# The opening of a fused two-block kernel: the first four weight strips in quarters among the modulation's tiles, and a new order of small work before and after the first columns

**Trace summary.** How to read it: one execution, slowest core, us unless ns; L and a number is a source line. 1 busy time by engine, 2 the same in 40 slices (tenths; PEclk the granted TensorE clock), 3 DMA queues, 4 the chain that set the end, 5 groups by cost and what they waited for, 6 DMA issues and landing times.

```text
span 1737.2 us, 23483 instructions
## 1 busy us (share of the span) xinstructions
PE 1700.1 (98%) x8326; PEld 1389.6 (80%) x8326; DVE 1090.9 (63%) x1923; ACT 636.6 (37%) x934; POOL 66.8 (4%) x56
## 2 busy tenths in 40 slices
PE   7899999999999989999999999999999999999998
PEld 5688888887878858887888888888867888888887
DVE  4778578555745786559969973569685453434353
ACT  4321222234246563344222334442475342323231
POOL 0000000011000000200000000200001100000002
PEclk9999999999999999999999999999999999999999
DMA  9866666332423202537666532445201233333321
GB/s 321 247 210 194 183 203 195 114 99 85 118 70 97 85 1 73 163 104 215 196 204 192 172 99 78 138 140 128 66 1 38 68 113 97 97 97 97 96 85 49
DMA packets 357710, 218.42 MB, mean 126 GB/s; under 512 B 8544, under 2 KB 355716, under 8 KB 357636
## 3 DMA queue, kind: packets, MB, share of 16 engines
q1 hardware_dynamic: 357404, 217.37, 42.9%
q10 hardware_dynamic: 232, 0.09, 0.0%
HBM read 215.34 MB, written 2.11 MB: 125 GB/s over the span
## 4 chain that ended last, share of the span: by engine, by line
PE 91%; DVE 4%; SPq 1%; ACT 1%; issue 1%; DMA 1%; DVEq 0%; ACTq 0%
PE bank L699 26%; PE bank L701 26%; PE bank L700 26%; PE bank L740 1%; PE bank L741 1%; PE bank L744 1%; PE bank L868 1%; PE bank L857 1%; PE bank L787 1%; SPq L560 1%; PE bank L928 1%; DMA PBUF<-in_w_ada 1%; PE bank L1089 1%; PE bank L902 1%; DVE STAT L1714 1%
## 5 line engine op out<-in xcount | busy, mean ns | idle before, releaser
L699 PE MATMUL bank<-H_HI,W_HI 128*128 128x512 f32 x1292 | 504.3, 390 | 6.5 <-DVE W_LO L1552 3.0
L701 PE MATMUL bank<-H_HI,W_LO 128*128 128x512 f32 x1292 | 502.7, 389 | 0.0
L700 PE MATMUL bank<-H_LO,W_HI 128*128 128x512 f32 x1292 | 502.7, 389 | 0.0
L1198 ACT ACTIVATE W_HI<-RAW 128x1024 fp32r<-128x1024 f32 x278 | 292.3, 1055 | 475.6 <-PE bank L701 453.0
L1552 DVE TENSOR_TENSOR W_LO<-RAW,W_HI 128x1024 fp32r<-128x1024 f32 x278 | 340.9, 1226 | 87.6 <-ACT W_HI L1198 78.3
L699 PEld LDWEIGHTS bank<-H_HI,W_HI 128*128 128x128 f32 x1292 | 242.5, 188 | 60.4 <-issue 4.0
L699 PE MATMUL bank<-A_HI,W_HI 128*128 128x512 f32 x736 | 287.1, 390 | 0.0
L701 PE MATMUL bank<-A_HI,W_LO 128*128 128x512 f32 x736 | 286.4, 389 | 0.0
L700 PE MATMUL bank<-A_LO,W_HI 128*128 128x512 f32 x736 | 286.3, 389 | 0.0
L700 PEld LDWEIGHTS bank<-H_LO,W_HI 128*128 128x128 f32 x1292 | 242.6, 188 | 50.3 <-issue 0.2
L701 PEld LDWEIGHTS bank<-H_HI,W_LO 128*128 128x128 f32 x1292 | 242.5, 188 | 50.2
(11 more groups left out here) (295 smaller groups left out, 1515.8 us busy)
## 6 DMA issues: line engine op xcount, KB each, us to landing
RAW<-in_ffn_w SPq DMA_DIRECT2D x116, 512.0 KB, 4.9
GBUF<-in_w_ada SPq DMA_DIRECT2D x32, 1024.0 KB, 7.0
RAW<-in_mlp_w SPq DMA_DIRECT2D x64, 512.0 KB, 3.8
RAW<-in_w_in SPq DMA_DIRECT2D x57, 512.0 KB, 3.9
GBUF<-in_ada_w SPq DMA_DIRECT2D x24, 1024.0 KB, 7.3
RAW<-in_w_out SPq DMA_DIRECT2D x16, 512.0 KB, 3.6
RAW<-in_ffn_w SPq DMA_DIRECT2D x16, 384.0 KB, 3.1
PBUF<-in_w_ada SPq DMA_DIRECT2D x4, 1024.0 KB, 10.7
```

The source lines that it names most:

```text
L699: pe.matmul(dst, w_hi, x_hi, start=first and i == 0, stop=False)
L700: pe.matmul(dst, w_hi, x_lo, start=False, stop=False)
L701: mm = pe.matmul(dst, w_lo, x_hi, start=False, stop=last and i == len(blocks) - 1)
L1198: act.activation(strip_of(W_HI, slot), strip_of(RAW, slot), ACT.Copy).then_inc(hi_ready, 1)
```

**Timings so far.**

| what | value |
|---|---|
| time, median of 3 runs | 1739.05 us (1738.7 to 1739.17) |
| profiled execution: its own time / its span | 1739.17 us / 1737.2 us |
| TensorE (PE) busy, matmuls | 1700.1 us (98%), x8326 |
| VectorE (DVE) / ScalarE (ACT) busy | 1090.9 us (63%) / 636.6 us (37%) |
| granted TensorE clock | 9 of 10 tenths or more in every slice (mean 0.999) |
| mean of one whole-strip split | W_HI on ACT 1055 ns, W_LO on DVE 1226 ns |
| mean of one product of Silu and strip (HF) on DVE | 686 ns |
| chain that ended last | PE 91%, DVE 4%, DMA 1%, SPq 1%, ACT 1%, issue 1% |

**Computes.**

```python
c_act = jax.nn.silu(c)
mod = (jnp.einsum('bd,dn->bn', c_act, w_ada[l]) + b_ada[l]).reshape(b, N_SUB, 3, D_MODEL)
h = rms_norm(x, norm_w[l, 0]) * (1 + mod[:, 0, 1][:, None, :]) + mod[:, 0, 0][:, None, :]
gu = jnp.einsum('bsd,df->bsf', h, ffn_w13[l, 0])      # 1024 x (2 * 2816)
g, u = jnp.split(gu, 2, axis=-1)
x = x + 0.5 * mod[:, 0, 2][:, None, :] * jnp.einsum('bsf,fd->bsd', jax.nn.silu(g) * u, ffn_w2[l, 0])
# ... mixer and second feed-forward of the first block, then the whole second block
```

**Modification.** The tiles of chunks 2 and 3 are loaded one by one instead of as a pair, the four strips come in quarters of two chunks each, and the queue's order becomes pair 0, quarter 0, chunk 2, quarter 1, chunk 3, quarter 2, pair 2, quarter 3, pair 3. The splits follow in quarters, after chunks 1, 3 and 5. Before chunk 0, ScalarE takes its square root before its copies of x, the copies are dealt out anew, the small rows are turned after two of VectorE's copies and the factors spread after three, and twelve filler matmuls become four. For the last chunk TensorE multiplies strips 0 and 1 by the high part before it waits for the low part. In the first turn of `ffn_up` the split of strip 4 moves behind Silu on ScalarE and behind the product HF on VectorE.

```diff
...
 
 
         X_ORDER = (6, 7, 4, 5, 0, 1, 2, 3)
-        X_ACT = (0, 4, 6)
+        X_DVE, X_ACT = (0, 3, 2, 1, 5), (4, 6, 7)
 
         def first_pair(p):
 
             return (GBUF[:, 0:2 * KC * GEM], GBUF[:, 2 * KC * GEM:4 * KC * GEM], PBUF[:, 0:2 * KC * GEM], PBUF3[:, :])[p]
 
...
+        FIRST_PARTS = ((0, 2), (2, 4), (4, 6), (6, KC))
+
+        def first_part(t, slot, part):
+
+            lo, hi = FIRST_PARTS[part]
+            return t[:, slot * STRIP + lo * P:slot * STRIP + hi * P]
 
...
+            def load_chunk(k):
+
+                tile = first_pair(k // 2).rearrange("p (s k n) -> p s k n", s=2, k=KC)
+                for i in range(2):
+                    at = i * D + k * P
+                    sp.dma_start(tile[:, i, :, k % 2 * P:(k % 2 + 1) * P], w_ada[:, :, at:at + P]).then_inc(pe_gem_in[k], 16)
+
...
-            def load_halves(half):
...
+            def load_part(part):
+
+                lo, hi = FIRST_PARTS[part]
                 for j in range(RING):
-                    src = w13[0][:, half * KC // 2:(half + 1) * KC // 2, j // 2 * P + j % 2 * FF:j // 2 * P + j % 2 * FF + P]
-                    sp.dma_start(first_half(RAW, j, half).rearrange("p (k n) -> p k n", k=KC // 2),
-                                 src).then_inc((first_raw, raw_in)[half][j], 16)
+                    col = j // 2 * P + j % 2 * FF
+                    sp.dma_start(first_part(RAW, j, part).rearrange("p (k n) -> p k n", k=hi - lo),
+                                 w13[0][:, lo:hi, col:col + P]).then_inc((first_raw + [raw_in])[part][j], 16)
 
...
             sp.wait_ge(x_in[0], 16)
             load_pair(0)
-            load_halves(0)
-            load_pair(1)
-            load_halves(1)
+            load_part(0)
+            load_chunk(2)
+            load_part(1)
+            load_chunk(3)
+            load_part(2)
             load_pair(2)
+            load_part(3)
             sp.wait_ge(x_turned, KC)
             sp.wait_ge(xsq_done, TT)
             load_pair(3)
...
 
                 for k in range(KC - 1):
                     modulate(k + 1)
-                    if k == 0:
-                        pe.wait_ge(first_hi, RING)
-                    if k == KC // 2:
+                    if k in (0, 2, 4):
+                        pe.wait_ge(first_hi, RING + k // 2 * RING)
+                    if k == 6:
                         pe.wait_ge(lo_ready, u0 + RING + RING)
                     pe.wait_ge(each[0], each[1] + k + 1)
                     at = [slice(s * STRIP + k * P, s * STRIP + (k + 1) * P) for s in range(RING)]
                     for s, cut in enumerate(at):
                         pe.matmul(bank[s][:, :], W_HI[:, cut], chunk(hi, k), start=k == 0, stop=False)
                     turn_modulation(k + 1)
-                    if k == 0:
-                        pe.wait_ge(first_lo, RING)
+                    if k in (0, 2, 4):
+                        pe.wait_ge(first_lo, RING + k // 2 * RING)
                     for s, cut in enumerate(at):
                         pe.matmul(bank[s][:, :], W_LO[:, cut], chunk(hi, k), start=False, stop=False)
                     pe.wait_ge(each[2], each[3] + k + 1)
                     for s, cut in enumerate(at):
                         pe.matmul(bank[s][:, :], W_HI[:, cut], chunk(lo, k), start=False, stop=False)
+                k = KC - 1
+                at = [slice(s * STRIP + k * P, s * STRIP + (k + 1) * P) for s in range(RING)]
                 pe.wait_ge(each[0], each[1] + KC)
+                for s in range(2):
+                    pe.matmul(bank[s][:, :], W_HI[:, at[s]], chunk(hi, k), start=False, stop=False)
+                    pe.matmul(bank[s][:, :], W_LO[:, at[s]], chunk(hi, k), start=False, stop=False)
                 pe.wait_ge(each[2], each[3] + KC)
-                for s in range(RING):
-                    products(bank[s][:, :], s, [(KC - 1, KC - 1)], hi, lo, S, first=False).then_inc(strip_done, 1)
+                for s in range(2):
+                    pe.matmul(bank[s][:, :], W_HI[:, at[s]], chunk(lo, k), start=False, stop=True).then_inc(strip_done, 1)
+                for s in range(2, RING):
+                    products(bank[s][:, :], s, [(k, k)], hi, lo, S, first=False).then_inc(strip_done, 1)
 
...
             pe.wait_ge(const_ready, 4)
             pe.wait_ge(rows_in, 16 * 14)
-            pe.wait_ge(x_dve, 3)
+            pe.wait_ge(x_dve, 2)
             for at, rows, n in ((16, ROWS1, V_ROWS), (128, ROWS2, M_CTX), (256, ROWS3, 2 * CK2)):
                 pe.transpose(bank[5][:, at:at + n], rows[:, :], IDENT[0:n, 0:n]).then_inc(cols_turned, 1)
+            pe.wait_ge(x_dve, 3)
             spread(warm=0)
-            pe.wait_ge(x_act, 1)
-            keep_warm(8)
+            pe.wait_ge(x_dve, 4)
+            keep_warm(4)
             modulate(0)
-            keep_warm(4)
             pe.wait_ge(cols_ready, 1)
             turn_modulation(0)
             pe.wait_ge(x_act, len(X_ACT))
...
 
                 def turn(it, u0, c0, split=0):
                     for p in range(2):
+                        first = split and p == 0
                         for j in (2 * p, 2 * p + 1):
-                            if j >= split:
+                            if not first:
                                 split_next(u0, it, j)
                         g = u0 + 2 * p
                         act.wait_ge(strip_done, it * RING + (g + 1 + RING))
                         act.activation(SG[:, p * S:(p + 1) * S], bank[g % RING][:, :], ACT.Silu).then_inc(silu_ready, 1)
+                        if first:
+                            split_next(u0, it, split)
                         act.wait_ge(bank_free, it * RING + (g + 2 + RING))
                         act.activation(chunk(A_HI, it * 2 + (c0 + p)), HF[:, p * S:(p + 1) * S], ACT.Copy).then_inc(ahi_ready, 1)
 
...
                     act.wait_ge(mod_summed, k - 1)
                 act.activation(GROW[:, k % 2 * GEM:(k % 2 + 1) * GEM], bank[6 + k % 2][:, 0:GEM], ACT.Copy).then_inc(grow_ready, 1)
 
-            def first_halves(half, slots=range(RING)):
-
-                for j in slots:
-                    act.wait_ge((first_raw, raw_in)[half][j], 16)
-                    act.activation(first_half(W_HI, j, half), first_half(RAW, j, half),
-                                   ACT.Copy).then_inc((first_hi, hi_ready)[half], 1)
+            def first_parts(part):
+
+                for j in range(RING):
+                    act.wait_ge((first_raw + [raw_in])[part][j], 16)
+                    act.activation(first_part(W_HI, j, part), first_part(RAW, j, part),
+                                   ACT.Copy).then_inc(hi_ready if part == 3 else first_hi, 1)
 
             for t in range(TT):
                 act.wait_ge(x_in[t], 16)
                 act.activation(SQ[:, :], XTOK[:, t * D:(t + 1) * D], ACT.Square, accum_out=STAT[:, 208 + t:209 + t]).then_inc(xsq_done, 1)
                 act.wait_ge(xsq_done, t + 1)
-            copy_x(X_ACT[0])
             act.activation(RMS[:, 0:TT], STAT[:, 208:208 + TT], ACT.Sqrt, bias=CONST[:, 0:1], scale=1.0 / D).then_inc(std_ready, 1)
-            for n in X_ACT[1:]:
+            for n in X_ACT:
                 copy_x(n)
             act.sem_inc(bank_free, RING)
             first_rows(0)
-            first_halves(0)
+            first_parts(0)
 
             def between_chunks(k):
 
                 if k + 1 < KC:
                     first_rows(k + 1)
-                if k in (1, 2):
-                    first_halves(1, (0, 1) if k == 1 else (2, 3))
+                if k in (1, 3, 5):
+                    first_parts((k + 1) // 2)
 
             for k in range(KC):
                 act.wait_ge(un_ready, un.add())
...
                 def turn(it, skip=False):
                     for c in range(per):
                         p, g = c % 2, u0 + 2 * c
-                        split_next(u0, it, 2 * c + (skip and c == 0), 2 * per)
+                        if c or not skip:
+                            split_next(u0, it, 2 * c, 2 * per)
                         dve.wait_ge(alo_ready, alo_own.add(0) - 1)
                         alo_own.add()
                         dve.wait_ge(silu_ready, silu.add())
                         dve.wait_ge(strip_done, it * 2 * per + (g + 2 + RING))
                         dve.tensor_tensor(HF[:, p * S:(p + 1) * S], SG[:, p * S:(p + 1) * S], bank[(g + 1) % RING][:, :],
                                           ALU.mult).then_inc(bank_free, 2)
-                        if c or not skip:
-                            split_next(u0, it, 2 * c + 1, 2 * per)
+                        split_next(u0, it, 2 * c + 1, 2 * per)
                         dve.wait_ge(ahi_ready, ahi.add())
                         dve.tensor_tensor(chunk(A_LO, it * per + c), HF[:, p * S:(p + 1) * S],
                                           chunk(A_HI, it * per + c).bitcast(F32), ALU.subtract).then_inc(alo_ready, 1)
...
                 dve.wait_ge(x_turned, n + 1)
```

(47 more changed lines are left out.)

**Forecast.** TensorE bounds the kernel, and less waiting in its first 70 us should reach the end: 1.2 us from loads plus 2.1 us from the last chunk's end make 3.3 us, so 1735.7 us, range 1734.2 to 1737.9.

**After the run.** Change in run time: -0.13%.

The changed kernel took 1737.26 us (median; 1734.95 to 1739.77) against 1739.87 us for the kernel before on the same chips. The ratio is 0.9987 with a 95% interval of 0.9981 to 0.9993, so about 2.3 us, or 0.13%, are gone; the two medians lie 2.6 us apart. The profiled execution took 1737.64 us with a span of 1735.9 us. TensorE is busy for 1701.6 us, against 1700.1 before.

What follows compares the result with a forecast made beforehand.

Steps and rivals of the forecast that it cites:

- the end's term: End of the last chunk: less waiting for H_LO and HF, about 2.1 us of 3.3 come free.
- the loads' term: Opening loads: pair 2 lands 0.8 to 1.8 us earlier, taken as 1.2 us.
- the load of Silu's table: Last chunk, ScalarE: runs while Silu waits, Silu about 2.9 us earlier; otherwise only 0.5 of the 2.1 us remains.
- strip 4's own split: End of the last chunk: W_HI and W_LO become last, and about 2.1 us of the 3.3 come free.
- the wait of 0.91 us for H_LO: Last chunk on TensorE: the 0.91 us no longer waited.
- half a megabyte less ahead of it: Opening queue: strips moved behind pair 2, which at 293 GB/s lands 1.8 us earlier.
- the 512-byte runs: Loads of chunks 2 and 3: 2.1 MB at about 293 instead of 340 GB/s, 1.0 us lost.
- The start of chunk 0: Opening: a good microsecond earlier, but ending as a longer wait for pair 2, so adding nothing.
- The strongest case for slower: Strips 5 to 8: quarter 3 split late, RAW free 12 us later, TensorE stands 7 us, about 1743 us; slower 0.05.

Runs made afterwards that it cites:

- the opening alone: The changed kernel with the last chunk and first turn put back as before; 1738.77 us against 1739.15 for the kernel before, ratio 0.9997.
- the end alone: The kernel before with only the new order of the last chunk and first turn added; 1736.8 us against 1739.15, ratio 0.9984.

**Why the prediction came near: the end's term held, the loads' term was lost to run length and clock.**

The forecast was 1735.7 us, 3.3 us below before, from 1.2 us in the loads and 2.1 us at the end of the last chunk. The change brought 2.3 us by the ratio, 0.9987 (0.9981 to 0.9993). That the time came near owes something to luck: the loads brought almost none of their 1.2 us (0.11), and a saving that the sum left out, at strip 5, made up for part of it.

**The main cause.** The gain comes from the new order at the end: for chunk 7, the last of the eight, weight strips 0 and 1 are multiplied by the high part of the activation before TensorE waits for the low part, H_LO, and the split of strip 4, the first of the next strips, moves behind the first Silu and behind HF, VectorE's product of that Silu and strip 1. With that alone added to the kernel before, the time fell by 2.35 us (ratio 0.9984, 0.9975 to 0.9993). With all the rest of the change and the end as before, it stayed where it was within the noise (ratio 0.9997, 0.9988 to 1.0006).

**The end: right in its mechanism, one strip left out.** The forecast said that the load of Silu's table would run while Silu still waited; it did, from 55.66 to 56.94 us, right behind the last H_HI, and Silu waited another 0.21 us for its bank. Its length, 1.28 us, agrees with the 1283 ns that the Trainium skill gives in "ScalarE: Activation LUTs", section "What ACT_TABLE_LOAD costs". It also said that strip 4's own split, W_HI and W_LO, would then come last; strip 4 waited 1.38 us for W_LO, where it had waited 2.39 us for HF, and the wait of 0.91 us for H_LO was gone. From the start of chunk 7's modulation to strip 4 the kernel before took 10.77 us (49.78 to 60.55) and the changed one 8.93 (51.17 to 60.10): 1.84 us saved, a little under the 2.1. What the sum left out was strip 5. Its wait for W_LO went from 1.14 to 0.29 us, since VectorE's work behind Silu starts earlier too (HF 6.8 us after the start of chunk 7's modulation, 57.96 against 51.17, instead of 10.0, 59.81 against 49.78), and to strip 5 the way is 14.95 us instead of 17.67, so 2.7 us were saved.

**The loads: the step that failed.** The forecast let pair 2, the modulation's tiles for chunks 4 and 5, land 1.2 us earlier: half a megabyte less ahead of it, minus 1.0 us for the 512-byte runs in which chunks 2 and 3 now came. Pair 2 released chunk 4 at 36.40 us instead of 36.51. The mechanism was right, but the cost of the run length was put too low, by a rate of 293 GB/s from a few slices of the kernel before. From 16.9 to 28.1 us the queue moved 269 GB/s, and 330 with the two chunks loaded as one pair in runs of 1 KB. That is 0.68 MB in 11.25 us, or 2.0 us at 340 GB/s, an estimate twice what was taken off. A second kernel with the one pair moved 333 GB/s in the first four of these six slices, as the first did, against 262, which alone is 1.6 us; its other two slices were slower (181 and 238 GB/s), for a reason that stays open. In this second kernel, which also has the eight fillers that the change took out, chunk 4 started at 33.94 us without a wait, and it took 5.5 us less than before, the gain of the end included (ratio 0.9964, 0.9950 to 0.9978). The Trainium skill, "DMA: Bandwidth & Descriptors", section "Specifications", has transfers of 512 bytes or more at line rate; here the stretch with two more megabytes in runs of 512 bytes ran a fifth slower, 269 against 330 GB/s, and the measurement decides.

**The start of chunk 0: harmless in the forecast, not in the run.** The forecast let chunk 0 start a microsecond earlier and called it worth nothing, a longer wait for pair 2. Chunk 0's modulation in fact started 0.14 us earlier (16.93 instead of 17.07), held for 0.88 us by its own tiles, but TensorE did come to chunk 4 1.05 us earlier (34.25 instead of 35.30). The longer wait was not free, and the clock was missing from the forecast. After the 2.15 us wait the granted clock read 0.57 from 36 to 40 us, mostly 1.2 GHz instead of 2.4, chunk 4's modulation took 1.93 us instead of 1.07, and chunk 7 began 1.39 us later than before. In the slowest execution of the opening alone the wait was 3.10 us, the clock 0.50, and chunk 5 began 2.9 us late although pair 2 came at the same moment as before. The Trainium skill, "TensorE: Matmul & The Clock Gate", section "HAM oscillation — how this bites in real kernels", tells of such a case: long enough waits for a DMA between groups of matmuls drop the clock, and the next group starts slow. The waits of 2.15 and 3.10 us had that outcome. But the length of a wait alone does not decide: in the kernel before, a wait of 2.39 us ahead of strip 4 was followed by matmuls at full speed, with a granted clock of 1.00. Fillers held the clock: with the twelve old ones and nine more ahead of chunk 4 it read 1.00 at both places, and the kernel, single chunks kept, took 2.7 us less than before (ratio 0.9983, 0.9974 to 0.9992), about what the end alone brings. The opening then neither cost nor gained anything that can be measured; the nine fillers themselves kept chunk 4 from starting before 35.93 us. Around chunk 0 the clock read 1.00 in all four profiles with twelve fillers and fell in three of the four with the four that the change left (0.86, 0.72 and 0.72 from 18 to 30 us).

**The strongest case for slower did not come.** The forecast feared that the late split of the last quarter would delay the next strips by 12 us and leave TensorE standing for 7. Strips 4 to 7 were issued from 49.06 us instead of 33.55, 15.5 us later, and ScalarE waited up to 3.78 us for a strip; but TensorE was busy for all of the 60 us from 70 to 130 us, as before. The slack behind the opening was enough for it.

**What stays open.** Of the opening's cost in the changed kernel, how much is run length and how much is clock on the median, and not only in the profiled execution, isn't settled: the two come together, since the late pair makes the wait behind which the clock falls. What decides whether it falls behind a given wait isn't settled either. And the steps of the new end, on TensorE, ScalarE and VectorE, were only run together, so their shares of its gain are not shown.

**What to carry to other kernels.**

Reordering loads to bring bytes earlier paid here only where they kept their run length; and the rate of a few slices with short runs, 293 GB/s, did not hold over a longer stretch of them, 269, so price a split transfer below the best such slices. Before removing filler matmuls or speeding up what comes before a wait, look whether the wait ends at a fixed landing: arriving earlier then only makes TensorE stand longer, and it may restart at half clock, as it did here. In front of a function that needs its table, ScalarE's idle time hid the load of 1.28 us here, so put the function first and the work that needs no table behind it.

**What the runs showed of the hardware that was not expected.**

A single wait of 2.15 us, after a stretch at full clock, was followed by matmuls at little over half speed (1.07 to 1.93 us for the same sixteen records), and one of 3.10 us by some 6 us at 0.50. Yet a wait of 2.39 us in the kernel before left the clock at 1.00, and one of 1.97 us at the same place, in the slowest run with the new opening and the old end, was followed by matmuls of 0.63 us instead of 0.40. The same opening fell into this at different places in different executions: in the changed kernel's profile at chunk 0 and at chunk 4, with the old end at chunk 4 and strip 4 and not at chunk 0. The eleven times of the opening with the old end spread over 6.6 us (1737.01 to 1743.63), and 33 times of the kernel before, taken beside them, over 2.6; with one pair in 1-KB runs, twelve fillers and the new end, where TensorE did not wait at chunk 4, five runs lay within 1.5 us (1733.57 to 1735.02). That the clock makes the whole of this scatter is not shown. And with chunks 2 and 3 in 512-byte runs the queue moved about a fifth slower than with them in 1-KB runs, 269 against 330 GB/s from 16.9 to 28.1 us.
